# Storing the residual rows earlier and scaling them behind the gather, in a two-layer encoder trunk with a grouped mixture of experts

## The chip, the core and the metric

The kernel runs on one core of a Trainium2 chip. The metric is the device time of one execution in microseconds (us), lower is better. The program is a single launch; host work is not counted.

## The reference, cut to what matters

```python
for l in range(2):
    h = rmsnorm(x, norm_mix[l]); z = h @ w_in[l]
    ...
    x = x + concatenate([ya, yb, yc]) @ w_out[l]
    h = rmsnorm(x, norm_ffn[l])
    x = x + hier_moe(h, router_group[l], router_expert[l],
                     expert_w_gate[l], expert_w_up[l], expert_w_down[l])
out = rmsnorm(x, norm_final)
```

`x` is 512 tokens by 1024 features in float32. `hier_moe` picks for each token one of 4 groups, then 2 of the 8 experts in that group. Each of the 32 experts computes `(silu(xb @ w_gate) * (xb @ w_up)) @ w_down` with a hidden width of 512 for the tokens that chose it, and the results come back to their tokens times a gate weight. `rmsnorm(x, w)` is `x * rsqrt(mean(x*x) + eps) * w`: for one token a single factor for the whole row, and a weight for each feature.

## The kernel before, in words

The residual stream `x` stays in SBUF for the whole run, as 4 tiles of 128 tokens by 1024 features. Each of the two layers is three blocks of code with a barrier of all engines between them.

**The mixer block** (`mixer_block`) computes the input projection, the three mixers and the output projection, column group by column group. The last two groups are the two halves of the output projection. TensorE leaves each half in the four PSUM banks `pz`, and VectorE adds it to `x` in `add_out` (L372), which raises the semaphores `pz_free0` to `pz_free3`. At the end of its list SyncE (L363 and on) requests the first 8 pieces of the expert weights.

**The router block** (`router_block`, L1163 and on) has the router's logits at its start. ScalarE squares the rows of `x` (L1219) and takes the root of their mean (L211), VectorE inverts it to `scale`, and ScalarE writes the scaled rows to `h` (L1225) and stores each tile of them to the DRAM tensor `h_rows` (L1227), from where they can be gathered by token. The last wait of ScalarE is for these four stores. Meanwhile VectorE finds the groups and experts (L1242 to L1279), the place of each token in its expert's list, and last the gate weights (L1290 to L1298), which it needs ScalarE's exponentials for. SyncE requests 10 more pieces of weights here.

**The expert block** (`expert_block`) begins with VectorE's comparison `hit` (L1618), which TensorE multiplies with the table `at` (L1499) to find which token sits in which place and with what weight. VectorE turns the answer into indices `idx` (L1624), and GpSimd gathers the rows of two experts at a time into `xg` with an indirect DMA (L1393). TensorE transposes them (L1460), VectorE multiplies them with the norm's weights of the features (L1572) into `xs`, and TensorE runs the expert: gate and up (L1424), down (L1437), and the way back to the tokens (L1452), which VectorE adds to `x` (L1580).

**The weights** come in pieces of 1 MB, 6 for an expert and 192 for a layer, in one fixed order. They live in a ring of 18 places: 8 in `arena`, memory that the mixer shares, and 10 in `e_raw`. SyncE requests piece n (n from 18 on) when TensorE has finished with piece n - 18, which the semaphore `used` tells it:

```python
for n in range(SLOTS, len(PIECES)):
    sp.wait_ge(sem["used"], unit_of(n - SLOTS) + 1)
    load_piece(sp, l, T, args, sem, n)
```

All plain transfers that SyncE starts stand in one DMA queue (q1 of the profile), those that ScalarE starts in another (q10), the gathers in a third (q0). All three share the same 16 DMA engines. The order of the work on each engine is written out by hand in these functions.

Of the kernel before, what the change touches and what calls it, by code (L numbers as in the profile page):

```python
# [16 lines left out]
P = 128  # L17
# [257 lines left out]
def mixer_block(nc, l, T, args, cst, sem):  # L275
# [5 lines left out]
    with ExitStack() as ctx:  # L281
# [93 lines left out]
        def _(sp):  # L375
# [17 lines left out]
            for n in range(IN_ARENA):  # L393
                load_piece(sp, l, T, args, sem, n)

# [767 lines left out]
def router_block(nc, l, T, args, cst, sem):  # L1163
# [3 lines left out]
    with ExitStack() as ctx:  # L1167
# [3 lines left out]
        h = sb("h", [TT, D])  # L1171
# [4 lines left out]
        pgrp = sb("pgrp", [TT, NG])  # L1176
        psum_ = sb("psum_", [TT])
# [5 lines left out]
        e2 = sb("e2", [TT])  # L1183
        one = sb("one", [2 * TT, NE])
# [6 lines left out]
        gate = sb("gate", [TT, 2])  # L1191
        gate_hi = sb("gate_hi", [2 * TT], F32R)
        gate_lo = sb("gate_lo", [2 * TT])
# [23 lines left out]
        def _(act):  # L1217
            for t in range(TT):
                act.activation(h[:, t, 512:D], x[:, t, 512:D], ACT.Square,  # L1219
# [12 lines left out]
            act.wait_ge(sem["h_stored"], 16 * TT)  # L1232

        @block.vector
        def _(dve):
# [19 lines left out]
            dve.reciprocal(scale[:], scale[:]).then_inc(sem["inverse_ready"], 1)  # L1255
# [33 lines left out]
            dve.wait_ge(sem["exps"], 2)  # L1289
            link(dve.tensor_reduce(psum_[:], pgrp[:], AX.X, ALU.add))  # L1290
            link(dve.tensor_scalar(gidx[:], e2[:], 1.0, None, ALU.add))
            link(dve.tensor_tensor(psum_[:], psum_[:], gidx[:], ALU.mult))
            link(dve.reciprocal(gate[:, :, 0], psum_[:]))
            link(dve.tensor_tensor(gate[:, :, 1], gate[:, :, 0], e2[:], ALU.mult))
            link(dve.tensor_copy(gate_hi[:], gate[:].rearrange("p t k -> p (t k)")))
            link(dve.tensor_tensor(gate_lo[:], gate[:].rearrange("p t k -> p (t k)"), gate_hi[:], ALU.subtract))
            dve.tensor_tensor(T["at"][:, :, NE:2 * NE], one[:], each(gate_hi[:], NE), ALU.mult)
            link(dve.tensor_tensor(T["at"][:, :, 2 * NE:3 * NE], one[:], each(gate_lo[:], NE), ALU.mult))  # L1298


ROUTER_SEMS = ["small", "h_stored", "h_ready", "inverse_ready", "both_ready", "counted",
# [8 lines left out]
IN_ARENA = 8  # L1310

# [36 lines left out]
def expert_block(nc, l, r, T, args, cst, sem):  # L1348
# [4 lines left out]
    sums, found = side[2:4], side[2]  # L1353
    xT = T["side_all"][:, 0:2, :].rearrange("p a b -> p (a b)")
    with ExitStack() as ctx:
# [3 lines left out]
        xg = sb("xg", [D])  # L1359
        xs = sb("xs", [KT, P])  # L1360
        hit = sb("hit", [2 * TT, P], F32R)
        idx = sb("idx", [PAIRS], I32)
        act_g = sb("act_g", [DE])
        hid = sb("hid", [DE])
# [6 lines left out]
        weight_of = sb("weight_of", [NE])  # L1371

# [17 lines left out]
        def _(pool):  # L1390
            def gather(pair):

                pool.indirect_dma_start(xg[:], None, T["h_dram"],  # L1393
# [11 lines left out]
            pool.wait_ge(sem["xg_turned"], PAIRS)  # L1405
# [3 lines left out]
        def _(pe):  # L1409
# [46 lines left out]
            def turn_x(q):  # L1456

                pe.wait_ge(sem["gathered"], 16 * q + 16)
                for kt in range(KT):
                    last = pe.transpose(xT[:, P * kt:P * kt + P], xg[:].rearrange("p (f k) -> p k f", k=KT)[:, kt, :],  # L1460
                                        ident)
                last.then_inc(sem["xg_turned"], 1)
# [343 lines left out]
```

## Time and profile before

| | us |
|---|---|
| median of 3 runs | 1705.44 |
| lowest and highest | 1705.25, 1706.99 |
| the profiled execution's own time | 1703.67 |
| its span in the trace | 1701.9 |
| TensorE busy in the span | 1485.8 (87%) |
| VectorE busy | 752.3 (44%) |
| ScalarE busy | 425.6 (25%) |
| mean granted TensorE clock | 0.946 |
| read from HBM | 463.61 MB |

The busy times are sums over the whole span. The span has very different stretches: in the mixers the DMA engines have little to do, in the expert blocks they move over 400 GB/s without a break. So the shares say little about a change at the border between the two, and the stretches there have to be read one by one. All times of the trace count from the span's start. The first layer's mixer ends at about 331 us, the second layer's at about 1168 us.

### The profile page before, as it was taken

What the parts mean: (1) busy time and instruction counts of PE and PEld (TensorE: products, weight loads), DVE (VectorE), ACT (ScalarE), POOL (GpSimd) and SP (SyncE); (2) the same over time, 40 slices, a digit from 0 to 9 for tenths busy, and PEclk for the clock granted to TensorE, in tenths of its full rate; (3) what the DMA queues carried; (4) which work ended last, traced back from release to release, by engine and by line L of the source; (5) the groups of instructions that cost most, each with busy time, mean ns of one, the idle gap of its engine ahead of it and who ended that gap; (6) DMA issues with size and microseconds to landing.
All of it is one profiled execution on the core that took longest, in us unless ns stands there. A gap on an engine that the chain in (4) does not pass through costs nothing. (4 is left out here: it accounts for less than half of the span.)

```text
span 1701.9 us, 19727 instructions
## 1 busy us (share of the span) xinstructions
PE 1485.8 (87%) x7560; PEld 849.5 (50%) x7560; DVE 752.3 (44%) x1504; ACT 425.6 (25%) x818; POOL 48.1 (3%) x50
## 2 busy tenths in 40 slices
PE   2969999739999999999758799994699999999994
PEld 2758887613344433333346698874234443433331
DVE  3375456313443434334434735553144343433434
ACT  3433444401111111111225244433011111111112
POOL 1000000000000000000010000000000000000000
PEclk9989999959999999999979899997799999999997
DMA  6211215179999999999442121164799999999992
GB/s 226 94 37 38 75 50 221 71 278 420 419 419 419 418 419 419 419 419 419 179 138 80 38 75 39 57 241 179 289 419 418 419 418 419 419 419 419 419 417 100
DMA packets 86375, 462.93 MB, mean 272 GB/s; under 512 B 10752, under 2 KB 23808, under 8 KB 36992
## 3 DMA queue, kind: packets, MB, share of 16 engines
q1 hardware_dynamic: 80512, 448.96, 65.1%
q0 software_dynamic: 4608, 8.40, 1.4%
q10 hardware_dynamic: 1152, 4.19, 0.6%
q8 instruction: 64, 1.05, 0.3%
q14 instruction: 39, 0.32, 0.1%
HBM read 463.61 MB, written 6.29 MB: 276 GB/s over the span
## 5 line engine op out<-in xcount | busy, mean ns | idle before, releaser
L1580 DVE TENSOR_TENSOR x<-x,side 128x512 f32<-128x512 f32 x256 | 164.9, 684 | 274.6 <-PE side L1452 274.6
L1424 PE MATMUL pz<-arena,xs 128*64 128x512 f32 x1088 | 253.8, 610 | 11.6 <-DMA arena<-in_expert_w_up 8.7
L1424 PE MATMUL pz<-e_raw,xs 128*64 128x512 f32 x960 | 221.7, 604 | 17.0 <-DMA e_raw<-in_expert_w_up 16.9
L896 DVE TENSOR_TENSOR w_lo<-raw,w_hi 128x384 fp32r<-128x384 f32 (+1 forms) x160 | 95.4, 610 | 188.3 <-ACT w_hi L714 187.9
L1437 PE MATMUL pz<-e_raw,hs 128*64 128x512 f32 x704 | 167.6, 609 | 6.3 <-DVE hs L1566 6.3
L461 PE MATMUL pz<-w_hi,a_hi 128*128 128x384 f32 (+1 forms) x448 | 168.5, 376 | 3.7 <-ACT arena L761 1.7
L1537 ACT ACTIVATE y_hi<-pz,weight_of 64x512 fp32r<-64x512 f32 x128 | 87.4, 683 | 332.6 <-PE side L1452 222.1
L1526 ACT ACTIVATE act_g<-pz 64x512 f32<-64x512 f32 x64 | 37.7, 590 | 500.6 <-PE pz L1424 500.6
L461 PE MATMUL pz<-w_hi,a_lo 128*128 128x384 f32 (+1 forms) x448 | 161.6, 361 | 0.0
L461 PE MATMUL pz<-w_lo,a_hi 128*128 128x384 f32 (+1 forms) x448 | 161.2, 360 | 0.0
L1424 PEld LDWEIGHTS pz<-arena,xs 128*64 128x64 f32 x1088 | 75.4, 139 | 149.1 <-issue 142.6
L1596 DVE SCALAR_TENSOR_TENSOR y_lo<-pz,weight_of,y_hi 64x512 fp32r<-64x512 f32 x128 | 95.9, 749 | 104.2 <-ACT y_hi L1537 102.1
L1424 PEld LDWEIGHTS pz<-e_raw,xs 128*64 128x64 f32 x960 | 67.3, 138 | 143.5 <-issue 142.1
L1452 PE MATMUL side<-y_hi,back 128*128 128x512 f32 x256 | 116.8, 456 | 5.7 <-DVE y_lo L1596 5.1
L714 ACT CAST w_hi<-raw 128x384 fp32r<-128x384 f32 (+1 forms) x160 | 87.2, 557 | 91.0 <-PE pz L461 90.7
L1452 PEld LDWEIGHTS side<-y_hi,back 128*128 128x128 f32 x256 | 48.7, 190 | 115.6 <-issue 104.3
L1560 DVE TENSOR_TENSOR hid<-act_g,pz 64x512 f32<-64x512 f32 x64 | 44.2, 691 | 135.4 <-ACT act_g L1526 134.4
L1452 PE MATMUL side<-y_lo,back 128*128 128x512 f32 x256 | 102.8, 402 | 0.0
L461 PEld LDWEIGHTS pz<-w_hi,a_hi 128*128 128x128 f32 x448 | 84.5, 189 | 26.4 <-issue 12.7
L1437 PEld LDWEIGHTS pz<-e_raw,hs 128*64 128x64 f32 x704 | 47.6, 138 | 94.7 <-issue 85.1
L461 PEld LDWEIGHTS pz<-w_hi,a_lo 128*128 128x128 f32 x448 | 84.5, 189 | 7.9
L461 PEld LDWEIGHTS pz<-w_lo,a_hi 128*128 128x128 f32 x448 | 84.7, 189 | 7.0
(246 smaller groups left out, 1598.1 us busy)
## 6 DMA issues: line engine op xcount, KB each, us to landing
e_raw<-in_expert_w_down SPq DMA_DIRECT2D x88, 1024.0 KB, 27.3
arena<-in_expert_w_gate SPq DMA_DIRECT2D x68, 1024.0 KB, 26.4
arena<-in_expert_w_up SPq DMA_DIRECT2D x68, 1024.0 KB, 26.8
e_raw<-in_expert_w_gate SPq DMA_DIRECT2D x60, 1024.0 KB, 27.0
e_raw<-in_expert_w_up SPq DMA_DIRECT2D x60, 1024.0 KB, 26.8
arena<-in_expert_w_down SPq DMA_DIRECT2D x40, 1024.0 KB, 27.4
raw<-in_w_in SPq DMA_DIRECT2D x12, 1536.0 KB, 6.9
raw<-in_w_in SPq DMA_DIRECT2D x4, 2048.0 KB, 12.4
```

The costliest lines, as they stand in the source:

```text
L461: last = pe.matmul(out, a, b, start=(kt == 0 and n == 0), stop=(kt == KT - 1 and n == 2))
L714: act.copy(w_hi[:, u % RING, 0:width], raw[:, g % 2, kt, 0:width]).then_inc(sem["hi_split"], 1)
L896: dve.tensor_tensor(w_lo[:, u % RING, 0:width], raw[:, g % 2, kt, 0:width], w_hi[:, u % RING, 0:width], ALU.subtract).then_inc(sem["lo_spl ...
L1424: last = pe.matmul(gu[e_par][CAP * w:CAP * w + CAP, :], xs[:, kt, CAP * e_par:CAP * e_par + CAP], source[w][:, 512 * k:512 * k + 512], sta ...
L1437: last = pe.matmul(yp[CAP * c:CAP * c + CAP, :], hs[:, f, :], source[:, D * k + 512 * c:D * k + 512 * c + 512], start=(f == 0), stop=(f == ...
L1452: last = pe.matmul(sums[i % 2][:], back[:, P * t:P * t + P], y[:, 512 * c:512 * c + 512], start=(n == 0), stop=(n == 1))
L1526: act.activation(act_g[CAP:P, :], gu[e % 2][0:CAP, :], ACT.Silu).then_inc(sem["silu_done"], 1)
L1537: act.activation(y_hi[CAP * par:CAP * par + CAP, 512 * c:512 * c + 512], yp[rows, :], ACT.Copy, scale=weight_of[rows, b:b + 1]).then_inc(s ...
L1560: dve.tensor_tensor(hid[CAP:P, :], act_g[CAP:P, :], gu[e_par][CAP:P, :], ALU.mult).then_inc(sem["hid_ready"], 1)
L1580: dve.tensor_tensor(to, to, sums[i % 2][:], ALU.add).then_inc(sem["combined"], 1)
L1596: dve.scalar_tensor_tensor(y_lo[to], yp[rows, :], weight_of[rows, b:b + 1], y_hi[to], ALU.mult, ALU.subtract).then_inc(sem["y_lo_ready"], 1)
```

## The change

The rows go to DRAM unscaled, and earlier. In the mixer block SyncE stores each half of each tile of `x` to a DRAM tensor `x_rows` as soon as the half's output projection has been added: 8 stores of 256 KB. The rows of `x_rows` have 16 more columns (`TAIL`), 1040 in all. In the router block ScalarE no longer scales and stores the rows. It stores only the factor `scale` of each row, copied 16 times, into the last 16 columns: one DMA of 4 pieces of 64 bytes for each partition, 512 in all. SyncE waits for all nine stores at the end of the router block.

In the expert block the gather brings rows of 1040 columns, and a new step `scale_rows` of ScalarE multiplies each row with the factor that came with it, from `xg` into a second tile `xh`, which TensorE then transposes. The next gather may start when `xg` has been scaled, where it had to wait for the transposes before. The gate weights are worked out in the expert block, behind the indices, and found by a second group of 8 matmuls. To make room, `hid` shares the memory of `act_g`, and `xh` that of `hit`.

```diff
@@ mixer_block, SyncE, at the end of its list
+            for half in range(2):
+                c = slice(512 * half, 512 * half + 512)
+                for t in range(TT):
+                    sp.wait_ge(sem[f"pz_free{t}"], bank_fills(9 + half, t))
+                    sp.dma_start(T["rows"][P * t:P * t + P, c], x[:, t, c]).then_inc(sem["rows_stored"], 16)
@@ router_block, SyncE
             sp.wait_ge(sem["small"], 16)
+            sp.wait_ge(sem["rows_stored"], 16 * (2 * TT + 1))
@@ router_block, ScalarE
             act.wait_ge(sem["inverse_ready"], 1)
-            for t in range(TT):
-                act.activation(h[:, t, :], x[:, t, :], ACT.Copy, scale=scale[:, t:t + 1]).then_inc(sem["h_ready"], 1)
-                act.wait_ge(sem["h_ready"], t + 1)
-                act.dma_start(T["h_dram"][P * t:P * t + P, :], h[:, t, :]).then_inc(sem["h_stored"], 16)
+            act.dma_start(T["rows"].rearrange("(t p) c -> p t c", p=P)[:, :, D:D + TAIL],
+                          scales[:]).then_inc(sem["rows_stored"], 16)
...
-            act.wait_ge(sem["h_stored"], 16 * TT)
+            act.wait_ge(sem["exps"], 2)
@@ router_block, VectorE
-            dve.reciprocal(scale[:], scale[:]).then_inc(sem["inverse_ready"], 1)
+            link(dve.reciprocal(scale[:], scale[:]))
+            dve.tensor_copy(scales[:], each(scale[:], TAIL)).then_inc(sem["inverse_ready"], 1)
@@ expert_block, GpSimd
             for q in range(1, PAIRS):
-                pool.wait_ge(sem["xg_turned"], q)
+                pool.wait_ge(sem["rows_scaled"], q)
                 gather(q)
@@ expert_block, TensorE
-                pe.wait_ge(sem["gathered"], 16 * q + 16)
+                pe.wait_ge(sem["rows_scaled"], q + 1)
@@ expert_block, ScalarE
+            def scale_rows(q):
+
+                act.wait_ge(sem["gathered"], 16 * q + 16)
+                if q == 0:
+                    act.wait_ge(sem["weights_found"], 1)
+                else:
+                    act.wait_ge(sem["xh_turned"], q)
+                act.activation(xh[:], xg[:, 0:D], ACT.Copy, scale=xg[:, D:D + 1]).then_inc(sem["rows_scaled"], 1)
+
             act.preload_act_table(ACT.Silu)
+            scale_rows(0)
             silu(0)
             for b in range(NE - 1):
+                if b % 2 == 0 and b < NE - 2:
+                    scale_rows(b // 2 + 1)
                 silu(b + 1)
                 high(b)
```

ScalarE's list through the router block and into the expert block. Before:

```order
L211 ACTIVATE scale<-scale 128x4 [waits mean_ready]
L1222 ACT_TABLE_LOAD
L1225 ACTIVATE h<-x,scale 128x1024 [waits inverse_ready]
L1227 DMA h_rows<-h 128x1024 [waits h_ready]
...
L1229 ACTIVATE pgrp<-pgrp 128x16 [waits exp_args]
L1231 ACTIVATE e<-e 128x4 [waits exp_args]
L1167 UNCONDITIONAL_BRANCH [waits h_stored]
```

Now (`scales` is the factor 16 times, `x_rows` the new DRAM tensor):

```order
L211 ACTIVATE scale<-scale 128x4 [waits mean_ready]
L1224 ACT_TABLE_LOAD
L1226 DMA x_rows<-scales 128x4x16 [waits inverse_ready]
L1229 ACTIVATE group_parts<-group_parts 128x16 [waits exp_args]
L1231 ACTIVATE e<-e 128x4 [waits exp_args]
L1172 UNCONDITIONAL_BRANCH [waits exps]
L1788 TENSOR_LOAD rounds [waits barrier_Pool_Activation_PE_DVE_SP_release]
L1789 UNCONDITIONAL_BRANCH
L1526 UNCONDITIONAL_BRANCH
L1554 ACT_TABLE_LOAD
L1552 ACTIVATE xh<-xg 128x1024 [waits weights_found,gathered]
L1531 ACTIVATE act_g<-pz 64x512 [waits used]
```

Four copies of 128x1024 and four stores have left the block; one store has come, and one copy stands at the head of the expert block.

TensorE's list at the head of the expert block. Before:

```order
L1499 MATMUL side<-at,hit 128x96 [waits hit_ready]
L1499 MATMUL side<-at,hit 128x96 x7
L1460 MATMUL side<-const,xg 128x128 [waits gathered]
L1460 MATMUL side<-const,xg 128x128 x7
L1424 MATMUL pz<-arena,xs 64x512 [waits w1,w0,xs_ready]
```

Now:

```order
L1499 MATMUL side<-at,hit 128x32 [waits hit_ready]
L1499 MATMUL side<-at,hit 128x32 x7
L1504 MATMUL side<-at,hit 128x64 [waits gates_ready]
L1504 MATMUL side<-at,hit 128x64 x7
L1460 MATMUL side<-const,xh 128x128 [waits rows_scaled]
L1460 MATMUL side<-const,xh 128x128 x7
L1424 MATMUL pz<-arena,xs 64x512 [waits w1,w0,xs_ready]
```

One group of 8 matmuls of 96 columns has become one of 32 and one of 64, and the transposes wait for ScalarE in place of the DMA.

## Rows read from the trace of the kernel before

**Rows 1.** The page's 40 slices of the span: busy share of the DMA engines in tenths

```profile
DMA  6211215179999999999442121164799999999992
```

**Rows 2.** Windows around the first layer's router block: busy of PE, PEld, DVE, ACT, POOL, then clock, DMA

```profile
303.00:333.00 30.00, 28.25 (x173) 24.50 (x171) 5.50 (x8) 10.41 (x21) 0.00 (x0) 1.00 0.00 1
...
346.00:360.00 14.00, 0.00 (x0) 0.00 (x0) 0.62 (x2) 0.00 (x0) 0.00 (x0) 0.50 1.02 426
366.00:379.00 13.00, 7.67 (x24) 3.29 (x26) 1.23 (x1) 0.00 (x0) 1.75 (x2) 0.52 0.17 48
385.00:600.00 215.00, 215.00 (x990) 86.20 (x988) 91.91 (x158) 29.92 (x46) 7.92 (x8) 1.00 1.01 419
```

**Rows 3.** Timeline of the first layer's router block: start, duration, instruction, idle before and releaser

```profile
337.79 1.15 ACT L1225 ACTIVATE h<-x,scale 128x1024 f32<-128x1024 f32 x1
...
342.76 0.74 DVE L1285 TENSOR_SCALAR at<-one,const 128x64 fp32r<-128x64 f32 x4
...
344.44 0.17 DVE L1290 TENSOR_REDUCE psum_<-pgrp 128x4 f32<-128x16 f32 x1 [0.94 <-ACT e L1231]
...
346.21 0.42 DVE L1298 TENSOR_TENSOR at<-one,gate_lo 128x256 fp32r<-128x256 f32 x1
360.45 1.28 ACT L1540 ACT_TABLE_LOAD   x1 [16.11 <-PEq L1692]
```

**Rows 4.** Instructions on h_rows, first layer: the four stores, least, median, most time to landing

```profile
L1227 ACTq DMA_DIRECT2D h_rows<-h x4: 326/326/352, 339.0 to 343.7; - x4
...
DMA to landing us min/median/max: 8.6/11.8/15.0
```

**Rows 5.** Instructions on e_raw, first layer, the last piece requested in the router block

```profile
L1344 SPq DMA_DIRECT2D e_raw<-in_expert_w_up x1: 443/443/443, 339.8 to 339.8; - x1
...
DMA to landing us min/median/max: 27.5/27.5/27.5
```

**Rows 6.** Timeline of the first layer's expert block from its first instruction

```profile
361.94 1.94 PE L1499 MATMUL side<-at,hit 128*128 128x96 f32 x8 [21.41 <-DVE hit L1618]
...
364.52 0.17 DVE L1624 TENSOR_TENSOR idx<-token_of,empty 128x16 int32<-128x16 f32 x1
...
365.63 1.14 POOL L1393 DMA_INDIRECT xg<-h_rows,idx  x1 [4.22 <-DVE idx L1624]
...
369.93 1.97 PE L1460 MATMUL side<-const,xg 128*128 128x128 f32 x8 [6.05 <-DMA xg<-h_rows,idx]
...
373.30 13.06 PE L1424 MATMUL pz<-arena,xs 128*64 128x512 f32 x48 [1.39 <-DVE xs L1572]
```

**Rows 7.** Instructions on xg, GpSimd: the first layer's 13 gathers from 417.9 to 766.3

```profile
L1393 POOL DMA_INDIRECT xg<-h_rows,idx x13: 988/989/992, 417.9 to 766.3; - x13
...
DMA to landing us min/median/max: 7.9/8.1/8.6
```

**Rows 8.** Timeline of the first layer, SyncE: the first request that waits for a freed ring place

```profile
379.71 0.34 SPq L1344 DMA_DIRECT2D arena<-in_expert_w_gate  x1
```

**Rows 9.** Timeline of the first layer, VectorE: the two halves of the output projection added; TensorE's last matmuls

```profile
296.50 2.73 DVE L372 TENSOR_TENSOR x<-x,pz 128x512 f32<-128x512 f32 x4 [4.72 <-PE pz L461]
...
323.78 2.73 DVE L372 TENSOR_TENSOR x<-x,pz 128x512 f32<-128x512 f32 x4 [7.02 <-PE pz L461]
...
329.57 1.92 PE L660 MATMUL side<-w_router,y 128*128 128x36 f32 x16
```

**Rows 10.** The second layer: timeline of ScalarE, then times to landing of its four stores and first gather

```profile
1175.08 1.15 ACT L1225 ACTIVATE h<-x,scale 128x1024 f32<-128x1024 f32 x1
...
1198.06 1.28 ACT L1540 ACT_TABLE_LOAD   x1 [16.45 <-PEq L1692]
...
L1227 ACTq DMA_DIRECT2D h_rows<-h x4: 326/327/341, 1176.3 to 1180.9; - x4
...
DMA to landing us min/median/max: 9.0/12.3/15.5
...
DMA to landing us min/median/max: 3.2/3.2/3.2
```

More of the change, by code:

```diff
@@ L1182, in router_block @@
         etop_i = sb("etop_i", [TT, 8], U32)
-        e2 = sb("e2", [TT])
-        one = sb("one", [2 * TT, NE])
+        one = T["one"]
         both = sb("both", [TT, NE], BF16)
@@ L1218, in _ @@
             for t in range(TT):
-                act.activation(h[:, t, 512:D], x[:, t, 512:D], ACT.Square,
+                act.activation(junk[:, t, :], x[:, t, 512:D], ACT.Square,
                                accum_out=squares[:, TT + t:TT + t + 1]).then_inc(sem["squares_done"], 1)
@@ L1287, in _ @@
             link(last)
[L1289 to L1301, printed above, removed]
+ROUTER_SEMS = ["small", "inverse_ready", "both_ready", "counted",
                "squares_done", "mean_ready", "root_ready", "exp_args", "exps", "dve_chain"]
@@ L1310 @@
 IN_ARENA = 8
+TAIL = 16
 def expert_weights(args):
@@ L1352, in expert_block @@
     gu, yp, hT = pz[0:2], pz[2], pz[3]
-    sums, found = side[2:4], side[2]
+    sums, found, weights = side[2:4], side[2], side[3]
     xT = T["side_all"][:, 0:2, :].rearrange("p a b -> p (a b)")
@@ L1357, in sb @@
             return ctx.enter_context(nc.sbuf_tensor(name, [P] + shape, dt))
-        xg = sb("xg", [D])
+        xg = sb("xg", [D + TAIL])
         xs = sb("xs", [KT, P])
-        hit = sb("hit", [2 * TT, P], F32R)
+        with nc.sbuf_tensor("hit", [P, 2 * TT, P], F32R) as hit:
+            pass
+        xh = sb("xh", [D])
         idx = sb("idx", [PAIRS], I32)
         act_g = sb("act_g", [DE])
-        hid = sb("hid", [DE])
+        hid = act_g
         hs = sb("hs", [FT, CAP])
@@ L1371, in expert_block @@
         weight_of = sb("weight_of", [NE])
+        psum_ = sb("psum_", [TT])
+        gidx = sb("gsum", [TT])
+        gate = sb("gate", [TT, 2])
+        gate_hi = sb("gate_hi", [2 * TT], F32R)
+        gate_lo = sb("gate_lo", [2 * TT])
+        one, pgrp, e2 = T["one"], T["group_parts"], T["e2"]
         spare = T["arena"][:, 0:TT * D].rearrange("p (t d) -> p t d", d=D)
@@ L1391, in gather @@
             def gather(pair):
-                pool.indirect_dma_start(xg[:], None, T["h_dram"],
+                pool.indirect_dma_start(xg[:], None, T["rows"],
                                         bass.IndirectOffsetOnAxis(ap=idx[:, pair:pair + 1], axis=0),
@@ L1498, in _ @@
             for n in range(2 * TT):
-                last = pe.matmul(found[:, 0:3 * NE], hit[:, n, :], T["at"][:, n, :], start=(n == 0),
+                last = pe.matmul(found[:, 0:NE], hit[:, n, :], T["at"][:, n, 0:NE], start=(n == 0),
                                  stop=(n == 2 * TT - 1))
             last.then_inc(sem["tokens_found"], 1)
+            pe.wait_ge(sem["gates_ready"], 1)
+            for n in range(2 * TT):
+                last = pe.matmul(weights[:, 0:2 * NE], hit[:, n, :], T["at"][:, n, NE:3 * NE], start=(n == 0),
+                                 stop=(n == 2 * TT - 1))
+            last.then_inc(sem["weights_found"], 1)
             turn_x(0)
@@ L1624, in _ @@
             dve.tensor_tensor(idx[:], token_of[:], empty[:], ALU.add).then_inc(sem["idx_ready"], 1)
-            link(dve.tensor_copy(weight_of[:], found[:, NE:2 * NE]))
-            link(dve.tensor_tensor(weight_of[:], weight_of[:], found[:, 2 * NE:3 * NE], ALU.add))
+            link(dve.tensor_reduce(psum_[:], pgrp[:], AX.X, ALU.add))
+            link(dve.tensor_scalar(gidx[:], e2[:], 1.0, None, ALU.add))
+            link(dve.tensor_tensor(psum_[:], psum_[:], gidx[:], ALU.mult))
+            link(dve.reciprocal(gate[:, :, 0], psum_[:]))
+            link(dve.tensor_tensor(gate[:, :, 1], gate[:, :, 0], e2[:], ALU.mult))
+            link(dve.tensor_copy(gate_hi[:], gate[:].rearrange("p t k -> p (t k)")))
+            link(dve.tensor_tensor(gate_lo[:], gate[:].rearrange("p t k -> p (t k)"), gate_hi[:], ALU.subtract))
+            dve.tensor_tensor(T["at"][:, :, NE:2 * NE], one[:], each(gate_hi[:], NE), ALU.mult)
+            dve.tensor_tensor(T["at"][:, :, 2 * NE:3 * NE], one[:], each(gate_lo[:], NE),
+                              ALU.mult).then_inc(sem["gates_ready"], 1)
+            dve.wait_ge(sem["weights_found"], 1)
+            link(dve.tensor_copy(weight_of[:], weights[:, 0:NE]))
+            link(dve.tensor_tensor(weight_of[:], weight_of[:], weights[:, NE:2 * NE], ALU.add))
             link(dve.tensor_scalar(rk, rk, -float(CAP), None, ALU.add))
@@ L1671, in trunk @@
         lt = sb("lt", [3, 2])
-        T["h_dram"] = nc.dram_tensor("h_rows", [S, D], F32, kind="Internal").ap()
+        T["rows"] = nc.dram_tensor("x_rows", [S, D + TAIL], F32, kind="Internal").ap()
         T["lb_dram"] = nc.dram_tensor("lower_bounds", [DEPTH, P, 2], F32, kind="Internal").ap()
@@ L1752, in trunk @@
                     nc.sbuf_tensor("rank", [P, TT, 2], F32) as T["rank"], \
+                    nc.sbuf_tensor("one", [P, 2 * TT, NE], F32) as T["one"], \
+                    nc.sbuf_tensor("group_parts", [P, TT, NG], F32) as T["group_parts"], \
+                    nc.sbuf_tensor("e2", [P, TT], F32) as T["e2"], \
                     nc.sbuf_tensor("ffn_w_rows", [P, KT], F32) as T["ffn_w"]:
```

21 lines of the change are left out of this document (9 added, 12 removed).

## The prediction

> **What bounds the kernel now.** I read the page's slices first. The share of the DMA engines is mostly 1 to 4 tenths in the two mixers and 9 or more in the two long stretches of experts [rows 1]. The windows show why [rows 2]: from 385 to 600 us the DMA engines are at 1.01 and move 419 GB/s, while from 303 to 333 they do nothing, and from 366 to 379 their share is 0.17. An expert stage must fetch 192 - 18 = 174 pieces of 1.05 MB after its first place is freed: 182.5 MB, at 419 GB/s 435 us. So its end hangs on when this stream begins, and that is the first request that waits for a freed place, at 379.7 [rows 8]. A microsecond off the way to it is a microsecond off the run, once for each layer.
>
> That way is in the timeline. From 346 to 360 TensorE, VectorE and ScalarE do next to nothing [rows 2]: VectorE's last instruction of the router block ends at 346.6, ScalarE's first of the expert block starts at 360.45 [rows 3]. In between the barrier waits for the four stores of the rows. They were issued from 339.0 to 343.7 and took 8.6 to 15.0 us, the last the longest [rows 4], so the last landed at 358.7; the block followed 1.8 us behind. Then come `hit`, the 8 matmuls, the indices at 364.7, the gather, its landing 4.3 us after its start at 365.6, the transposes at 369.9 and the first expert's matmuls at 373.3 [rows 6]. TensorE begins cold, at a granted clock of 0.52 over 366 to 379, the 1.2 GHz level for nearly all of it [rows 2].
>
> **The change, part by part.** The profiled run took 1703.7 us, 1.7 below the median of 1705.4, so I work out a difference and apply it to both.
>
> *The eight row stores* cost nothing. The first four can go from 297 to 299, the last four from 324 to 327, behind the adds of 2.73 us for four [rows 9]. Their 2.1 MB take 5 us of engines that stand at 0.00 [rows 2]. SyncE issues each in some 0.35 us (0.326 for ScalarE's stores, 0.443 for a request of weights [rows 4, 5]) and is done by 328; TensorE ends the mixer only at 331.5 [rows 9]. Without that cover they would push back the 10 requests of the router block by up to 3 us, which lands nowhere either, since those pieces are complete 12 us before the first is replaced.
>
> *The store of the factors* now sets the end of the router block. It is issued where the first scaling copy stood, at 337.8 [rows 3], and needs 512 rows of 64 bytes in DRAM: 32 for each of the 16 DMA engines, as many as the four stores before had. Beside it stands SyncE's queue of up to 10 pieces. What a turn costs comes from two places. The four old stores landed at 347.6 and 358.7, 3.7 us apart on the mean [rows 4]; each had 8 rows for an engine, so 0.46 us for one row of 4 KB and what went between. The weights alone, at 419 GB/s [rows 2], take 2.5 us for a piece, 8 rows of 8 KB for an engine, 0.31 for each. The difference, 0.15, is the row of 4 KB itself: the engines took one row of each queue in turn. The first old store took 8.6 - 3.7 = 4.9 us besides. So the new one takes 4.9 + 32 x 0.31 = 14.8 us, and a little for its own rows: 15.0. It lands at 352.8. Its bounds: at best the waiting ends with VectorE, at 342.8 + 0.7 + 0.4 for the added copy = 343.9 [rows 3]; at worst a row of 64 bytes costs what one of 4 KB did, 4.9 + 32 x 0.46 = 19.6, landing at 357.4. I take 15.0, since the gathers have the nearest rows: 8 turns for an engine, landed after 7.9 to 8.6 us in 13 cases [rows 7]. So narrow a spread speaks for turns of single rows, and 4.9 + 8 x 0.31, with half of its rows at 0.15, is 8.0. Gain in the first layer 358.7 - 352.8 = 5.9 us. In the second the store can go at 1175.1 and lands at 1190.1, where the old ones landed at 1180.9 + 15.5 = 1196.4 [rows 10]: 6.3 us.
>
> The Trainium skill states another arbitration (DMA: Bandwidth & Descriptors, Queues, rings and completion order): an engine drains a packet of typically 9 to 17 descriptors from one queue before it switches. By it 32 rows would need some 3 switches in place of 32, and the store would land near 347. The gathers' spread of 0.7 us bears it out poorly; it is a rival below.
>
> *The gates* leave the router block, from 344.4 to 346.6 on VectorE [rows 3], and stand behind the indices: 2.2 us, then 8 matmuls of 64 columns at no more than the 1.9 us of the 8 of 96 [rows 6]. ScalarE's first copy waits for them. They end 4.2 us behind the indices; the gather's rows land 0.9 + 4.3 us behind them [rows 6]. So they cost nothing while the gather takes over 3.3 us, and in no case over 1.
>
> *The first gather* runs among more weights. The 10 pieces were complete at 339.8 + 27.5 = 367.3 [rows 5], 1.7 us after its start. Without 2.1 MB of rows they are complete 5.0 us earlier, at 362.3; the gather starts at 365.6 - 5.9 = 359.7, 2.6 us ahead of that. Bounds are 3.2 us [rows 10] and 8.1 amid full load [rows 7]. I add the 0.9 us of longer company: 5.2. In the second layer 3.2 becomes 4.3, the value of a start 1.7 us ahead. Loss: 0.9 and 1.1 us.
>
> *The copy in ScalarE* between gather and transposes is 1.15 us [rows 3] and one handover of 0.15: 1.3 us in each layer. The other 15 of a layer are hidden: a gather is asked for every 29.0 us (417.9 to 766.3 in 12 steps) and lands in 8.1 [rows 7], ScalarE is busy 29.9 us of 215 [rows 2], and the copy stands ahead of an activation that waits for 16 more matmuls. The next gather even starts earlier. Were that cover gone, 30 copies of 1.15 would cost TensorE 35 us, of which the DMA stream would forgive what TensorE has in hand.
>
> *Sum.* First layer -5.9 + 0.9 + 1.3 = -3.7, second -6.3 + 1.1 + 1.3 = -3.9, together -7.6 us. The profiled execution's time becomes 1696.1, and the median **1697.8 us**, 0.45% less. A measurement of this kernel can tell about 0.2%, 3.4 us, from no change.
>
> **Rivals.**
> *Sooner.* The small rows go in bunches. With two pieces of weights between them the store lands 9.7 us after its issue, at 347.5: 11.2 us gained. But then the first gather starts at 354.4 into full load and takes 8.1, 3.8 more. First layer -11.2 + 3.8 + 1.3 = -6.1, second -11.6 + 4.9 + 1.3 = -5.4: 1693.9. With no wait at all, VectorE's end at 343.9 decides: -9.7 and -9.0, 1686.7. The steady gathers speak against it; nothing here shows 64-byte rows among weights.
>
> *Slower: small writes are dear.* If each row of 64 bytes costs a turn of 0.60, two weight rows, the store lands at 361.9 and 1199.2, later than the old ones by 3.2 and 2.8. With the copy, and a first-layer gather shortened by 1.0, that is +3.5 and +4.1: 1713.0. It decides from a turn of 0.43 on, a landing at 356.5. For it: no row of the trace has such a write under load. Against: even the turn with a row of 4 KB took 0.46. The Trainium skill gives a reason why it might be (DMA: Bandwidth & Descriptors, Specifications): writes under 512 bytes are a read, a change and a write. No run here shows its price.
>
> *No change.* Rows of 4,160 bytes travel as two pieces, and the gather under load needs 8 more turns, 2.4 us in each layer: -1.3 and -1.5, 1702.6, within 0.2%. That the pieces come just after TensorE's start anyway is excluded: its first 32 matmuls use places filled in the mixer.
>
> **Chances.** Forecast 0.60, sooner 0.20, slower 0.08, no change 0.12. The range takes in the forecast's bounds (a landing at 357.4 gives 1705; most of that is left out), sooner down to 1686.7, and no change: 1686.5 to 1703.5, leaving out some 0.13. Faster by over 0.2% is sooner and nearly all of the forecast, 0.76; within 0.2% 0.15; slower 0.09.
>
> **What would show it.** Right: the idle stretch of the router block shrinks by about 6 us; the store of the factors lands after about 15 us; the first gather takes 4 to 6; one copy of 1.15 us stands ahead of the transposes; the first request for a freed place comes 3 to 5 us earlier, relative to the mixer's end; and the length of the stage from there on is unchanged. Wrong: a landing after 10 or after 20 us, a first gather over 6, or a stage after the first request that is longer than 450 us.

## The result, and the profile after

The changed kernel takes 1689.88 us (median of 4 runs, 1687.63 to 1693.82), the kernel before 1705.35 beside it (4 runs, 1704.32 to 1706.99). The ratio is 0.9911, 95% interval 0.989 to 0.9932: 15.5 us less. The forecast was 7.6 us less. The time lies in the range; the direction is right, and the size is half of what was measured. The profiled execution took 1691.02 us (before: 1703.67), its span is 1689.2.

The router block and the head of the expert block are where the change acts. ScalarE's timeline of the first layer, then SyncE's; columns as in [rows 3]:

```profile
332.18 0.63 ACT L1221 ACTIVATE junk_r<-x 128x512 f32<-128x512 f32 x1 [2.85 <-PEq L1721]
...
335.47 1.28 ACT L1224 ACT_TABLE_LOAD   x1
336.30 0.39 ACTq L1226 DMA_DIRECT2D x_rows<-scales  x1
...
352.27 1.28 ACT L1554 ACT_TABLE_LOAD   x1 [12.41 <-PEq L1721]
361.63 1.15 ACT L1552 ACTIVATE xh<-xg 128x1024 f32<-128x1024 f32 x1 [8.07 <-DMA xg<-x_rows,idx]
```

```profile
296.19 29.64 SPq L399 DMA_DIRECT2D x_rows<-x  x8
...
338.06 0.39 SPq L1335 DMA_DIRECT2D e_raw<-in_expert_w_up  x1
371.56 0.34 SPq L1335 DMA_DIRECT2D arena<-in_expert_w_gate  x1
```

The instructions on `x_rows`, ScalarE, first layer: the store of the factors.

```profile
L1226 ACTq DMA_DIRECT2D x_rows<-scales x1: 387/387/387, 336.3 to 336.3; - x1
...
DMA to landing us min/median/max: 14.2/14.2/14.2
```

Timeline of the rest of the way, on VectorE, GpSimd and TensorE:

```profile
341.99 0.74 DVE L1286 TENSOR_SCALAR at<-one,const 128x64 fp32r<-128x64 f32 x4
356.30 0.17 DVE L1641 TENSOR_TENSOR idx<-token_of,empty 128x16 int32<-128x16 f32 x1
357.42 1.13 POOL L1393 DMA_INDIRECT xg<-x_rows,idx  x1 [4.16 <-DVE idx L1641]
358.67 1.91 PE L1504 MATMUL side<-at,hit 128*128 128x64 f32 x8 [3.01 <-DVE at L1651]
362.83 1.97 PE L1460 MATMUL side<-const,xh 128*128 128x128 f32 x8 [2.25 <-ACT xh L1552]
366.19 1.12 PE L1424 MATMUL pz<-arena,xs 128*64 128x512 f32 x2 [1.40 <-DVE xs L1589]
```

VectorE's work of the router block ends at 342.7, the next block begins at 352.27. In between nothing is waited for but the store of the factors, issued at 336.30 and landed 14.2 us later, at 350.5. The block follows 1.8 us behind, as before. The first gather lands 4.2 us after its start, ScalarE's copy is where it was expected, and the second group of matmuls ends at 360.6, 1.0 us ahead of the gathered rows: the gates cost nothing.

The windows, columns as in [rows 2]: the end of the mixer, the middle of the idle stretch, TensorE's first 6 us on the first expert, and the stage.

```profile
303.00:333.00 30.00, 27.23 (x168) 23.68 (x166) 6.16 (x13) 11.23 (x24) 0.00 (x0) 0.98 0.12 44
346.00:352.00 6.00, 0.00 (x0) 0.00 (x0) 0.00 (x0) 0.00 (x0) 0.00 (x0) 0.50 1.01 421
366.20:372.20 6.00, 6.00 (x22) 1.97 (x24) 0.00 (x0) 0.00 (x0) 0.00 (x0) 0.74 0.02 6
385.00:600.00 215.00, 215.00 (x986) 86.13 (x984) 93.47 (x161) 39.83 (x55) 7.91 (x8) 1.00 1.01 419
```

The row stores fill a stretch in which the DMA engines stood at 0.00: now 0.12. In the stage ScalarE's busy time has gone from 29.9 to 39.8 us of 215, by the copies, and TensorE is at 215.0 and the DMA engines at 1.01 in both kernels [rows 2]: the copies are hidden.

To compare the two, I count each layer from ScalarE's first instruction of the router block (332.18 here, 333.21 before). Times are us from there, first / second layer, in the profiled executions; the last column is the mean over layers and over all profiled executions of the two kernels in this study (4 of before, 3 of after).

| | before | after | forecast, change | change of the means |
|---|---|---|---|---|
| expert block starts | 27.24 / 27.56 | 20.09 / 19.55 | -5.9 / -6.3 | 27.09 to 19.86: -7.2 |
| from there to the first expert's matmuls | 12.85 / 11.67 | 13.92 / 14.17 | +2.2 / +2.4 | 12.29 to 14.10: +1.8 |
| from there to the first request for a freed place | 6.41 / 6.33 | 5.37 / 6.16 | 0 | 5.93 to 5.83: -0.1 |
| first request, all three together | 46.50 / 45.56 | 39.38 / 39.88 | -3.7 / -3.9 | 45.31 to 39.79: -5.5 |
| from the request to the last row of 16 down matmuls of the last expert, its start | 455.16 / 454.94 | 455.15 / 454.90 | 0 | 454.5 to 455.8 in every trace |

So the way to the first request is 7.1 and 5.7 us shorter in these two executions, and the stage behind it is as long as it was, to 0.1 us. That is 12.8 us, and the two spans differ by 12.7. The rest cancels: the tail and the border between the layers are 2.4 us shorter, the first mixer 1.0, and the second mixer, whose code hardly differs, is 3.8 us longer. Its windows, before, then after:

```profile
859.00:1170.00 311.00, 279.96 (x1710) 236.99 (x1710) 160.40 (x334) 129.07 (x279) 2.81 (x2) 0.95 0.25 91
```

```profile
848.00:1164.00 316.00, 284.54 (x1710) 240.72 (x1710) 160.51 (x336) 130.66 (x281) 3.67 (x3) 0.93 0.27 96
```

The same 1710 matmuls, at a mean granted clock of 0.93 in place of 0.95. From its first DMA the second mixer takes 309.9 to 311.6 us in the four traces of before, 312.9 to 315.4 in the three of after, and 310.3 to 313.7 in the seven other versions with the change, whose mixer is the same. So its length is not the change's doing, and one execution is no measure of a difference of 3 us. What follows takes differences from landmarks in the trace where it can, and from ratios of many runs where not.

### The profile page after: what moved, and what is told of

Read it like the earlier page. It is cut to its first block and busy times, and to the rows that moved or that the text cites. A ratio compares the mean times of both kernels' runs of the same rounds, so it can differ in the third digit from the quotient of the medians.

```text
span 1689.2 us, 19827 instructions
## 1 busy us (share of the span) xinstructions
PE 1487.1 (88%) x7576; PEld 853.5 (51%) x7576; DVE 752.2 (45%) x1506; ACT 453.0 (27%) x842; POOL 48.1 (3%) x50
## 3 DMA queue, kind: packets, MB, share of 16 engines
q8 instruction: 64, 1.05, 0.3%
## 5 line engine op out<-in xcount | busy, mean ns | idle before, releaser
L1577 DVE TENSOR_TENSOR act_g<-act_g,pz 64x512 f32<-64x512 f32 x64 | 44.3, 692 | 134.2 <-ACT act_g L1531 133.2
L466 PEld LDWEIGHTS pz<-w_hi,a_hi 128*128 128x128 f32 x448 | 84.5, 189 | 26.5 <-issue 12.7
## 6 DMA issues: line engine op xcount, KB each, us to landing
e_raw<-in_expert_w_up SPq DMA_DIRECT2D x60, 1024.0 KB, 26.8
```

The source lines that it names most:

```text
L466: last = pe.matmul(out, a, b, start=(kt == 0 and n == 0), stop=(kt == KT - 1 and n == 2))
L1577: dve.tensor_tensor(hid[CAP:P, :], act_g[CAP:P, :], gu[e_par][CAP:P, :], ALU.mult).then_inc(sem["hid_ready"], 1)
```

## The experiments

Three questions: did the store of the factors cost what the forecast said and for the reason it gave; why is the gain larger; can the wait be had for less. The twelve kernels ran in three groups of four, each group beside its own runs of the kernel before, whose medians were 1700.20, 1701.72 and 1700.33 us. Pairs of times as 19.8 / 19.8 are first / second layer, from ScalarE's first instruction of the router block.

**The change again, unaltered** (first group).

> The changed kernel, unaltered, once more. Theory A (the gain is real and larger than forecast, because each step of the way to the first expert was shorter than I priced it): the time is 14 to 17 us below the kernel before, the first request for a freed ring place comes 38.5 to 40.5 us after the router block's first ScalarE instruction in both layers (before: 46.5 and 45.6), and the small store lands 13.5 to 14.5 us after its issue. Theory B (half of the gain was the luck of the clock in the mixers): 8 to 12 us below, with the same landings.

1687.64 us (6 runs), ratio 0.9917 (0.9902 to 0.9933): 14.1 us less by the ratio, at the lower edge of theory A, and 12.6 by the medians, between the two. The first requests, at 39.3 / 40.1, are where theory A had them. A third set, in the last group, gave the same:

> The changed kernel once more, beside the kernel before and beside the version with 7 pieces held back. The border is 19.5 to 20.1 us, the first matmul's start 33.7 to 34.1, the length from the first request to the last matmuls 455 us. The run is 11 to 16 us below the kernel before.

1687.52 us (6 runs), ratio 0.9923 (0.9905 to 0.9941). The factors land after 13.8 / 14.1 us in the first of these two and 13.7 / 14.5 in the second; the block starts at 19.8 / 19.8 and 19.6 / 20.3.

**The gates back in the router block**, VectorE's nine instructions and their wait as in the kernel before, with one group of 8 matmuls of 96 columns:

```diff
@@ router_block, VectorE, at its end
+            dve.wait_ge(sem["exps"], 2)
+            link(dve.tensor_reduce(psum_[:], pgrp[:], AX.X, ALU.add))
...
@@ expert_block, TensorE
-                last = pe.matmul(found[:, 0:NE], hit[:, n, :], T["at"][:, n, 0:NE], start=(n == 0),
+                last = pe.matmul(found[:, 0:3 * NE], hit[:, n, :], T["at"][:, n, :], start=(n == 0),
...
-            pe.wait_ge(sem["gates_ready"], 1)
...
@@ expert_block, ScalarE, scale_rows(0)
-                    act.wait_ge(sem["weights_found"], 1)
+                    act.wait_ge(sem["tokens_found"], 1)
```

> One part of the change undone: the gate weights are worked out in the router block again and found by one group of 8 matmuls of 96 columns. Theory C (TensorE's second group of matmuls, 1.9 us of work while the gather is under way, lets the clock rise earlier in the first expert): without it the time from the first expert's first matmul to the first request for a freed place returns from 5.4 to about 6.4 us in the first layer, and the run is 1 to 2 us slower than the changed kernel. Rival (the clock's rise is at a moment of its own): no change of that time beyond 0.3 us on the mean of the two layers, and the same run time within 1 us. In both, the router block ends at the same moment, since VectorE has 8 us to spare there.

1689.69 us, 0.9942 (0.9922 to 0.9961). The first expert's matmuls start at 34.3 / 33.3, where the unaltered change beside it has 33.9 / 34.1, and from there to the first request it takes 5.3 / 5.8 us, not the 6.4 of theory C. The median is 2.0 us above the unaltered change's, with intervals that overlap. The gates stand beside other work in either place; moving them is worth nothing that shows.

**TensorE busy ahead of the first expert**, by idle transposes of a constant into a bank that nobody reads:

```diff
@@ expert_block, TensorE
             last.then_inc(sem["tokens_found"], 1)
+            for n in range(11):
+                pe.transpose(yp[:, 0:P], cst("causal"), ident)
...
             last.then_inc(sem["weights_found"], 1)
+            for n in range(8):
+                pe.transpose(yp[:, 0:P], cst("causal"), ident)
```

> The changed kernel with 19 idle transposes of a constant on TensorE: 11 between the two groups of lookup matmuls, 8 between the second and the first transposes, all at times at which TensorE waits, so that it is busy almost without a break from the lookup to the first expert. Theory C: the clock is up 3 to 5 us earlier, the first expert's first 16 matmuls take 3.6 to 4.5 us in place of 5.4 and 6.2, and the run is 2 to 4 us faster than the changed kernel. Rival (no effect of earlier work on the clock): the same, or up to 1 us slower by the transposes that run late.

1688.01 us, 0.9923 (0.9904 to 0.9942). TensorE's timeline, first layer:

```profile
354.56 2.61 PE L1504 MATMUL pz<-const 128*128 128x128 f32 x11
...
359.46 1.97 PE L1511 MATMUL pz<-const 128*128 128x128 f32 x8
```

And its clock over the first 6 us of the first expert, 0.60, where the change itself had 0.74 over the same stretch in the profile after:

```profile
365.50:371.50 6.00, 6.00 (x18) 1.89 (x20) 0.00 (x0) 0.00 (x0) 0.00 (x0) 0.60 0.02 5
```

From the first matmuls to the first request it takes 6.2 / 5.7 us. That was my explanation for the shorter 5.37 in the profile after: the second group of matmuls stands close ahead of the expert and would raise the clock from its lower level (1.2 GHz, a granted 0.5) sooner. It falls: with 19 matmuls more the stretch is no shorter, and it scatters in every version, from 5.4 to 6.4 us in the kernel before and from 5.2 to 6.4 in those with the change.

**Eight of the ten pieces held back** until all rows are stored:

```diff
@@ router_block, SyncE
-            for n in range(IN_ARENA, SLOTS):
+            for n in range(IN_ARENA, IN_ARENA + 2):
                 load_piece(sp, l, T, args, sem, n)
-            sp.wait_ge(sem["small"], 16)
             sp.wait_ge(sem["rows_stored"], 16 * (2 * TT + 1))
+            for n in range(IN_ARENA + 2, SLOTS):
+                load_piece(sp, l, T, args, sem, n)
+            sp.wait_ge(sem["small"], 16)
```

> SyncE requests 2 of the router block's 10 pieces of weights, then waits until all rows and factors are stored, and then requests the other 8. Theory T (the small store is slow since each of its 32 rows for an engine waits for one row of weights, 0.31 us): with only 2 pieces in the queue, which are gone some 7 us after the block's start, the store lands 3 to 6 us after its issue in place of 14, VectorE's end decides, and the expert block begins 12 to 13 us after the router block's start in place of 20. The first gather then runs among weights and takes 8 us, so the first expert begins 3 to 4 us earlier than in the changed kernel and the run is 5 to 9 us faster. Rival (the store is slow by itself, small writes to DRAM): it lands after 12 us or more, and since the 8 pieces come later the run is the same or slower than the changed kernel.

1686.26 us, 0.9918 (0.9898 to 0.9938). The instructions on `x_rows` (ScalarE's store), then SyncE's and ScalarE's timeline:

```profile
DMA to landing us min/median/max: 4.2/4.2/4.2
```

```profile
332.32 0.86 SPq L1337 DMA_DIRECT2D e_raw<-in_expert_w_down  x2
340.19 0.33 SPq L1337 DMA_DIRECT2D e_raw<-in_expert_w_gate  x1
...
344.07 0.44 SPq L1337 DMA_DIRECT2D e_raw<-in_expert_w_up  x1
346.29 1.28 ACT L1556 ACT_TABLE_LOAD   x1 [6.93 <-PEq L1723]
```

With the queue nearly empty the same store lands after 4.2 us (5.2 in the second layer), not 14: the other 9 to 10 us are company, not the price of 512 small writes. But the block does not start at 12 to 13 us, as I expected, only at 14.6 / 15.3. SyncE now has 8 requests to issue behind the wait, from 340.19 to 344.5, and it is the last at the barrier. And the first gather, with all those weights ahead of it, takes 8.8 / 8.2 us. Of the 5 us gained at the block's start 0.9 are left at the first expert's matmuls (33.1, mean 34.0 with the change). The time shows no difference, where 5 to 9 us were expected.

**The kernel before against itself** (second group).

> The kernel before, unaltered, once more: what of the difference between the two traces is fixed and what comes and goes. Theory A: the block border (router block's start to expert block's start 27.2 and 27.6 us, to the first request 46.5 and 45.6) repeats within 0.3 us, and the mixers (311 to 315 us), the last matmuls and the time from the first matmul to the first request vary by 1 us or more with the granted clock, in this kernel as in the changed one. Theory B: these latter repeat too, so that their differences belong to the change. The ratio to itself is 1 within 0.2%.

1698.97 us (12 runs), ratio 0.9984 (0.9969 to 0.9998). In the last group, again:

> The kernel before once more, for more traces of its fixed and its varying stretches. Theory D (the change also shortens the way from the first layer's last work to the second mixer's first load: 7.2 and 6.0 us in two traces of the kernel before, 4.9 to 5.9 in eight of its descendants): 6 us or more here. Rival (that stretch varies in every kernel): below 5.9 in this one or in its twin of this call. The block border is 26.8 to 27.6 us, the first matmul's start 38.5 to 40.1, in both theories.

1701.49 us (12 runs), ratio 1.001 (1.0 to 1.002). A last one, a single look:

> The twin: theory D expects 6 us or more from the first layer's last root to the second mixer's first load, the rival below 5.9 in one of the two.

1696.85 us. The same program against itself differs by 0.1 to 0.16%, up to 2.7 us, and of the two intervals one ends just short of 1 and the other begins at it. A difference of that size between two kernels is not to be believed from one group of runs. With the first trace, the three give the landmarks of before: the block starts at 26.8 to 27.6, the first expert's matmuls at 38.5 to 40.1. The repeat's block starts, 26.9 / 26.8, are 0.3 and 0.8 from the first trace's, so even this landmark does not repeat within the 0.3 us that theory A gave it.

**The factors stored twice**, the second time into a DRAM tensor of their own:

```diff
@@ router_block, SyncE
-            sp.wait_ge(sem["rows_stored"], 16 * (2 * TT + 1))
+            sp.wait_ge(sem["rows_stored"], 16 * (2 * TT + 2))
@@ router_block, ScalarE
+            act.dma_start(T["more"].rearrange("(t p) c -> p t c", p=P),
+                          scales[:]).then_inc(sem["rows_stored"], 16)
```

> The changed kernel with a second store of the factors, of the same 512 rows of 64 bytes, to a tensor that nobody reads, right behind the first in ScalarE's queue, and waited for. Theory T (each row waits for one row of weights, 0.31 us): 32 more turns, so the second store lands 9 to 11 us after the first, some 23 to 24 us after the router block's 4.1 us issue, near the end of the ten pieces, and the expert block begins at 28 to 30 us after the router block's start in place of 20. Rival (rows go in bunches of 9 or more, so a store costs a few waits): it lands at most 5 us after the first, and the block begins by 25 us.

1703.57 us in the single run. The instructions on `x_rows` and on `more_rows`, first layer:

```profile
L1226 ACTq DMA_DIRECT2D x_rows<-scales x1: 420/420/420, 335.1 to 335.1; - x1
...
DMA to landing us min/median/max: 13.9/13.9/13.9
```

```profile
L1228 ACTq DMA_DIRECT2D more_rows<-scales x1: 608/608/608, 335.6 to 335.6; - x1
...
DMA to landing us min/median/max: 22.6/22.6/22.6
```

The second lands at 358.2, 9.2 us behind the first at 349.0; in the second layer it is 9.2 us too. Both have the same 512 rows, 32 for a DMA engine, so a row costs 9.2 / 32 = 0.287 us beside weights, and the first store is 4.8 us and 32 of these, 14.0. Forecast were 4.9 and 0.31. The block starts at 29.0 / 29.4. The trace also counts the packets of each queue, from the first row of the first store to the last of the second, in the first layer:

```profile
DMA packets 2111, 7.84 MB, mean 419 GB/s; under 512 B 1162, under 2 KB 1162, under 8 KB 1162
...
q1 hardware_dynamic: 1062, 7.77, 98.3%
q10 hardware_dynamic: 1049, 0.07, 3.8%
```

2111 - 1162 = 949 of them are rows of weights of 8 KB, beside the 1024 rows of 64 bytes: 0.93 for each, and 0.93 x 0.31 is 0.288. So the engines do take nearly one row of each queue in turn, by the landings and by the count; the rival "in bunches" expected the pair some 5 us apart at most, and "small writes are dear" a row of over 0.43. Both fall. The Trainium skill (DMA: Bandwidth & Descriptors, Queues, rings and completion order) has an engine drain a packet, typically 9 to 17 descriptors, before it turns to another queue. Here the trace disagrees: by the forecast's working of that rule the first store, issued at 335.1, would have landed near 344, and it landed at 349.0, with the second taking 9.2 us more. The Trainium skill says that an engine reads, changes and writes where a transfer is under 512 bytes (DMA: Bandwidth & Descriptors, Specifications). That has no visible price in this mix: with the 1024 small rows among the weights the engines still move 419 GB/s, as without them [rows 2].

**Seven pieces later still**, in the expert block, where no one waits for SyncE:

```diff
@@ router_block, SyncE
-            for n in range(IN_ARENA, SLOTS):
+            for n in range(IN_ARENA, IN_ARENA + 3):
                 load_piece(sp, l, T, args, sem, n)
@@ expert_block, SyncE, ahead of the requests for freed places
+            for n in range(IN_ARENA + 3, SLOTS):
+                load_piece(sp, l, T, args, sem, n)
```

> Only 3 of the 10 pieces are requested in the router block, the other 7 at the start of the expert block. Theory T: the small store meets a queue that is empty 9 us after the block's start, lands by 10 us, VectorE's end decides, and the expert block begins at 12 to 13 us in place of 20. The first gather runs at 17.5 among 7 pieces and takes 8 to 9 us, so the first matmuls begin at 30 to 31 in place of 34 and the first request comes at 36 to 37 in place of 39.4 to 40. The run is 5 to 7 us faster than the changed kernel. Rival (what the gather loses eats what the barrier gains, as with 8 pieces held back): within 1.5 us of the changed kernel.

1679.88 us (5 runs), ratio 0.9874 (0.9852 to 0.9895); the unaltered change did not run in this group. Again, beside the unaltered change, in the last group:

> The version with 3 pieces in the router block and 7 at the start of the expert block, beside the changed kernel on one chip: if its gain is real, it is 4 to 8 us below the changed kernel; if it was drift, within 2 us.

1683.82 us (5 runs), ratio 0.9904 (0.9889 to 0.9919), and 3.7 us below the unaltered change of the same group: just short of the 4 to 8 expected, and not within the 2 of drift. ScalarE, TensorE and SyncE in the trace of this second one:

```profile
336.60 0.39 ACTq L1226 DMA_DIRECT2D x_rows<-scales  x1
...
345.19 1.28 ACT L1555 ACT_TABLE_LOAD   x1 [5.02 <-PEq L1722]
```

```profile
360.08 1.97 PE L1461 MATMUL side<-const,xh 128*128 128x128 f32 x8 [6.59 <-ACT xh L1553]
```

```profile
345.90 0.34 SPq L1335 DMA_DIRECT2D e_raw<-in_expert_w_up  x1
...
368.63 0.33 SPq L1335 DMA_DIRECT2D arena<-in_expert_w_gate  x1
```

The factors land after 6.8 us (6.8 to 8.5 in the four layers of both runs), the block starts at 12.7 / 14.3 (first run of it: 13.9 / 12.9), up to 1.3 us later than expected, the gather takes 8.5 us in place of 4.4, and the first request comes at 36.9 on the mean of four layers, 2.9 ahead of the change. It has the lowest time in both of its groups. Beside the unaltered change in one group the intervals overlap, so the lead rests on the landmark as well: all four first requests, 35.8 to 38.5, lie ahead of all six of the change, 39.3 to 40.1.

**Five pieces later**:

> The same with 5 pieces in the router block and 5 in the expert block. Theory T: the store lands when the 5 pieces are gone, 13 to 15 us after the block's start, the expert block begins at 15 to 17, and the gather, again among weights, takes 8 to 9 us, so the first matmuls begin at 33 to 35 and the run is within 2 us of the changed kernel.

The edit is the same with 5 in place of 3. 1691.65 us, ratio 0.9939 (0.9919 to 0.9959): not between the change and the seven later pieces, but no faster than the change. The factors land after 11.9 and 12.2 us, since five pieces, 40 rows for each engine, are company for most of their 32: 373 and 393 rows of weights stand among the 512 small ones in the two layers, where the three traces of the change have 478 to 523. And the gather meets the other five pieces and takes 8.2 / 7.9. It pays both prices: block at 17.8 / 18.0, first expert's matmuls at 35.7 / 35.5, where the change has 34.0. All are later than forecast, which had the block at 15 to 17 and the matmuls at 33 to 35. In these runs the store was quick only with fewer rows for an engine ahead of it than it has itself: 2 or 3 pieces, 16 or 24 rows.

## Why the forecast was half the change

*What bounds the kernel* held. The stage from the first request for a freed place to the last down matmuls took 454.5 to 455.8 us in every trace of every version, so a microsecond ahead of it is a microsecond of the run. In the first layer the last piece of weights lands 450.1 us after the first request in both kernels. (One sign of being wrong was set badly: "longer than 450 us" holds for the kernel before too, 455.) The row stores, the gates, and the 15 later copies cost nothing, each where it was placed. The wait was where it was put, its mechanism was that of single rows in turn, and the gather grew.

*The size was off in these terms*, the first of them most. They come from means over traces, four borders of before and three of after in each layer:

- **The store of the factors was priced 1.5 us too high in each layer.** Its issue was put at 337.8, where the scaling copy had stood, 4.58 us after the block's start; it came at 4.12. The step "issued where the first scaling copy stood" failed: that copy waited for the table load to end, a DMA does not, and it went out at 336.30 with the load under way from 335.47 to 336.75. That is 0.46. The landing was put at 15.0 and took 14.0 (13.7 to 14.5): a row's turn was 0.287 and not 0.31, and nothing came on top for the small rows themselves. 1.0. The block started 0.3 earlier before, too, in other executions than in the one I worked from. So -6.1 became -7.2.
- **The first layer's gather was priced 0.8 us too high, the second layer's about right.** The first gather of the first layer takes 4.1 to 4.3 us before and 4.2 to 4.5 after, on the mean +0.1 and not +0.9. That of the second takes 3.2 to 3.4 before and 4.4 to 4.6 after, +1.2 where the forecast had +1.1. The step "3.2 becomes 4.3, the value of a start 1.7 us ahead" failed. In the repeat of before the second layer's gather starts 1.7 us ahead of the end of the weights and takes 3.3, and with the doubled store both start after all weights have landed and take 4.5 / 3.4. So the two layers differ by themselves. One thing that differs is in the packets while the first gather runs: first layer and second layer before, then the first layer of the change.

```profile
DMA packets 198, 0.59 MB, mean 138 GB/s; under 512 B 91, under 2 KB 91, under 8 KB 160
...
DMA packets 160, 0.21 MB, mean 63 GB/s; under 512 B 110, under 2 KB 110, under 8 KB 158
...
DMA packets 283, 1.25 MB, mean 290 GB/s; under 512 B 97, under 2 KB 97, under 8 KB 166
```

  Those between 2 and 8 KB are the gather's rows: 160 - 91 = 69 in the first layer, 158 - 110 = 48 in the second. Why the longer company of weights costs the second layer 1.2 us and the first nearly nothing is not shown. Copy and handover take 1.20 (361.63 to 362.83), not 1.3. From the block's start to the matmuls it is +1.3 and +2.4, where the forecast had +2.2 and +2.4.
- Together -6.1 / -4.8 to the first expert's matmuls and -6.3 / -4.7 to the request, not -3.7 / -3.9: 11.0 us, where the sum had 7.6.
- **A stretch that the sum left out, and that gives next to nothing.** From the first layer's last root to the first DMA of the second mixer it is 6.0 to 7.2 us in the four traces of before and 4.9 to 5.9 in all ten of the kernels with the change, 5.4 on the mean of the change itself. Timeline of that place up to TensorE's first matmul, the kernel before, then the change, of the last group:

```profile
850.11 0.20 ACT L211 ACTIVATE scale<-scale 128x4 f32<-128x4 f32 x1 [0.23 <-DVE scale L218]
...
856.58 0.33 SPq L376 DMA_DIRECT2D arena<-in_norm_mix  x1
...
864.38 1.97 PE L434 MATMUL side<-const,y 128*128 128x128 f32 x8 [16.41 <-DVE y L227]
```

```profile
844.07 0.20 ACT L211 ACTIVATE scale<-scale 128x4 f32<-128x4 f32 x1 [0.23 <-DVE scale L218]
...
849.47 0.33 SPq L376 DMA_DIRECT2D arena<-in_norm_mix  x1
...
857.65 2.61 PE L439 MATMUL side<-const,y 128*128 128x128 f32 x11 [15.72 <-DVE y L227]
```

  That is 1.05 us, once in the run, at SyncE's first DMA. Of it 0.1 is left at TensorE's first matmul, which starts 14.3 us after the root on the mean of before (13.8 to 15.0) and 14.2 on that of the change (13.6 to 14.6). So it is no term of the gain. What makes it is not settled.

So the landmarks account for 11.0 us. The three ratios of the change are 15.2, 14.1 and 13.1 us on a kernel of 1705, with intervals of 11.6 to 18.8, 11.4 to 16.7 and 10.1 to 16.2: only the last holds 11.0. The 2 to 4 us between are claimed by no landmark. They may be chance of the stretches that vary by themselves (mixers by 5 us with the clock, the rise of the clock at the first expert by 1.2, the tail by 1.8), since a kernel against itself gave up to 2.7. The traces themselves lean the other way: their spans are 8.5 us shorter on the mean, as the second mixer happened to be slow in the three of the change. Whether those 2 to 4 us are the change's or chance stays open.

*The rivals.* "Sooner" would have been nearest in time, 1686.7 to 1693.9, and for the wrong reason: its bunches fell with the doubled store. "Small writes are dear" fell with it. "No change", by a gather of twice the pieces, fell with the gathers of the stage. Twelve of the first layer, from 429.6 to 747.3:

```profile
DMA to landing us min/median/max: 8.0/8.5/8.8
```

Before it was 7.9/8.1/8.6 [rows 7]; 8 more turns for an engine would be 2.4 more. And the change's first gather has 166 - 97 = 69 packets of rows, as before, so a row of 4,160 bytes travels as one piece. Gathers under load take some 0.3 to 0.4 us longer (the earliest of them 9.2 where it was 8.5), which the stage hides. (In "sooner" two pieces of 2.5 us behind 4.9 make 9.9, not 9.7; nothing hangs on it.)

*What I chose wrongly* is small, and what it moved lies on one side. The nearest row for the issue was a ScalarE activation, an instruction of another kind than the one that took its place; the turn was the time of a weight row alone, taken as a floor that it isn't; and 4.3 and 3.2 for the first gather were the two layers, steady in four traces each, which I read as a law of the start's distance from the end of the weights. That this law gave the second layer's +1.1 is luck.

## What to carry to other kernels

When many small transfers share the DMA engines with a long queue of large ones, count rows and not bytes: each row of the small transfer waits about one row of the large. To get it out quickly, either ask for the large ones after it, from a place where nobody waits for the engine that asks, or keep ahead of it fewer rows than it has itself; a half measure pays at both ends.

Before a term is taken from the instruction that "stood there", see what that instruction waited for, and whether the new one needs it. And before two values are read as a trend (3.2 against 4.3 us), see whether the two cases did the same work: here they were gathers of 48 and of 69 rows, and a repeat or two shows that each value stays with its layer. Last, follow a stretch that got shorter on to the next instruction that the run needs: 1.05 us at SyncE's first DMA was 0.1 at TensorE's first matmul.

## What the runs showed of the hardware that was not expected

- ScalarE issues a DMA while its activation table load is under way: issued 0.83 us after the load's start, the load taking 1.28.
- Eight requests of SyncE for 1 MB pieces, all room given, took 4.3 us (340.19 to 344.5), 0.54 each. Behind a wait at the end of a block this set the block's end.
- TensorE's granted clock at the first expert, 0.5 in the idle stretch ahead, came to a mean of 0.57 to 0.77 over the first 6 us, and with 19 matmuls more in front of it (0.60 and 0.69) was not sooner up.
- In nearly identical code the mean clock of the second mixer was 0.93 to 0.96, and its time 310 to 315 us.
- With 1024 rows of 64 bytes among the weights the DMA engines moved 419 GB/s, as with weights alone, and took 0.93 rows of weights for each small one.
